# Weight blocks kept in DRAM as bf16 at their first or second load and loaded from there afterwards

### Which function is being tuned?

```python
q, k, v, u = in_proj(rms_norm(xp, g_mix_pre[l]), w_in[l])          # w_in 1024 x 2560
a = band_attn_prompt(q, k, v, att_rel_bias[l])                     # 9 chunks of 64 frames
c = conv_branch(u_ext, w_dw[l], b_dw[l], conv_ln_g[l], conv_ln_b[l])
xp = xp + rms_norm(merge_out(a, c, ..., w_out[l]), g_mix_post[l])  # w_out 1024 x 1024
xp = xp + rms_norm(mem_attn(rms_norm(xp, g_mem_pre[l]), mk, mv, w_mem_q[l], w_mem_o[l]), g_mem_post[l])
xp = xp + rms_norm(sq_relu_mlp(rms_norm(xp, g_ffn_pre[l]), w_ffn_up[l], w_ffn_down[l]), g_ffn_post[l])
# sq_relu_mlp: square(relu(hn @ w_up)) @ w_down, 1024 -> 4096 -> 1024; xs (the running streams) likewise
```

### What was edited?

Every weight block of a group is kept: of w_in in group 1, of the others in group 0 (wk and wv, used once, never). The block, rounded in its ring slot, is stored to a DRAM tensor of the core laid out 128 x 8 x 512; the store is issued behind the second load after its own. Loads of the block in later groups read that copy. A load into a slot waits for the stores that have read the slot, and a load of a copy for its store. The TURNS lists are new (not shown: another interleaving of the same steps on PE, ACT, DVE and SP).

```diff
 TURNS = {
...
 BLOCKS = place_blocks()
+
+KEPT_AT = collections.defaultdict(lambda: 0, q=1, k=1, v=1, ga=1, gb=1, wk=None, wv=None)
...
+    kept_d = {w: nc.dram_tensor("kept_" + w, [128, 8, 512], BF16).ap() for (g, w), *_ in BLOCKS if g == KEPT_AT[w[:2]]}
...
+        kept_sem = [st.enter_context(nc.semaphore("d_kept%d" % i)) for i in range(NSLOT)]
...
         def weight_program():
             pool = Engine(nc.gpsimd)
+            fresh, stores, stored_at = [], [0] * NSLOT, {}
             load = nc.gpsimd.dma_start
+
+            def keep():
+
+                _, w, n, turn = fresh.pop(0)
+                pool.wait_ge(ring_sem[n], 16 * (turn + 1))
+                stores[n] += 1
+                stored_at[w] = n, stores[n]
+                load(out=kept_d[w], in_=ring[n][:]).then_inc(kept_sem[n], 16)
 
             def weights(blocks):
                 for (g, w), n, turn, released in blocks:
                     if released:
                         pool.wait_ge(*at(released[0] + "_ps", *released[1:]))
-                    load(out=ring[n][:], in_=block_source(w)).then_inc(ring_sem[n], 16)
+
+                    if stores[n]:
+                        pool.wait_ge(kept_sem[n], 16 * stores[n])
+                    if w in stored_at:
+                        m, count = stored_at[w]
+                        pool.wait_ge(kept_sem[m], 16 * count)
+                        load(out=ring[n][:], in_=kept_d[w]).then_inc(ring_sem[n], 16)
+                    else:
+                        load(out=ring[n][:], in_=block_source(w)).then_inc(ring_sem[n], 16)
+                    if fresh and fresh[0][0] == BLOCKS.index(((g, w), n, turn, released)) - 2:
+                        keep()
+                    if g == KEPT_AT[w[:2]]:
+                        fresh.append((BLOCKS.index(((g, w), n, turn, released)), w, n, turn))
```

More of the change, by code:

```diff
@@ L1 @@
+import collections
 import numpy as np
@@ L319 @@
 TURNS = {
[27 rows of a table removed]
-    "ACT": [(0, 119), (3, 1), (0, 3), (3, 3), (0, 3), (3, 1), (0, 6), (3, 1), (0, 1), (3, 1), (0, 2), (3, 1), (0, 8),
[20 rows of a table removed]
-    "DVE": [(0, 56), (1, 1), (0, 34), (1, 1), (0, 22), (1, 2), (0, 5), (1, 10), (0, 12), (1, 3), (0, 6), (1, 1),
[19 rows of a table removed]
[27 rows of a table added]
+    "ACT": [(0, 119), (3, 2), (0, 1), (3, 1), (0, 3), (3, 1), (0, 2), (3, 1), (0, 5), (3, 1), (0, 3), (3, 1), (0, 5),
[20 rows of a table added]
+    "DVE": [(0, 34), (1, 1), (0, 18), (1, 1), (0, 58), (1, 1), (0, 4), (1, 1), (0, 3), (1, 10), (0, 12), (1, 3),
[20 rows of a table added]
 }
```

### What does the profiler show before the change?

One profiled execution on the slowest core, in us unless ns is written; L12 is line 12 of the kernel. 1 busy time (PEld: TensorE's weight loads), 2 busy tenths in 40 slices (PEclk: granted clock), 3 DMA queues, 4 the chain that ended last, 5 costly groups with the idle time before them and its releaser, 6 DMA issues.

```text
span 1313.2 us, 20595 instructions; the slowest of 8 cores (1290.8 to 1313.2 us)
## 1 busy us (share of the span) xinstructions
PE 1090.2 (83%) x6748; PEld 538.9 (41%) x6748; DVE 585.3 (45%) x835; ACT 770.9 (59%) x1608; POOL 105.6 (8%) x126
## 2 busy tenths in 40 slices
PE   4859866756987699989989799999787899977895
PEld 2335532333454344434454344444453344433342
DVE  1344865335257543314288542354486514241124
ACT  5564786576368668633378866754388755352333
POOL 2020000000000010100100011101000101110100
PEclk9959966888998799989999889999898999998898
DMA  9999641553993569599989869799984697999982
GB/s 189 181 137 129 115 81 48 74 103 83 165 189 56 85 87 158 98 161 162 157 145 193 137 101 174 134 162 203 222 203 62 106 159 128 154 201 209 141 131 97
DMA packets 153544, 181.22 MB, mean 138 GB/s; under 512 B 20610, under 2 KB 138288, under 8 KB 153408
## 3 DMA queue, kind: packets, MB, share of 16 engines
q0 software_dynamic: 122048, 119.73, 66.0%
q1 hardware_dynamic: 31392, 60.17, 15.7%
HBM read 276.21 MB, written 23.33 MB: 228 GB/s over the span
## 4 chain that ended last, share of the span: by engine, by line
PE 52%; ACT 17%; DMA 15%; issue 9%; DVE 6%; ACTq 1%; another core or an unknown queue 0%; POOL 0%; DVEq 0%; POOLq 0%; SPq 0%
PE p_PB L1033 13%; PE p_PB L787 12%; PE p_PA L787 10%; PE p_PA L793 9%; DMA s_ring<-wdn 6%; DMA s_ring<-wup 4%; DMA s_ring<-w_in 3%; PE p_PA L907 2%; ACT s_P L1181 2%; ACT s_junk L1085 2%; ACT s_junk L1266 2%; PE p_PA L946 1%; PE p_PT L850 1%; ACT s_tCB L1300 1%; ACT s_xnb L1092 1%
## 5 line engine op out<-in xcount | busy, mean ns | idle before, releaser
L787 PE MATMUL p_PB<-s_hnB,s_ring 128*128 128x512 bf16 (+1 forms) x1088 | 252.8, 387 | 14.1 <-DMA s_ring<-wup 12.0
L1033 PE MATMUL p_PB<-s_ring,s_hid 128*128 128x512 bf16 x1024 | 239.3, 390 | 14.6 <-DMA s_ring<-wdn 8.3
L787 PE MATMUL p_PA<-s_UV,s_ring 128*128 128x512 bf16 x768 | 174.9, 389 | 2.8 <-DVE s_UV L1376 1.5
L1599 DVE TENSOR_TENSOR s_acc<-s_acc,p_PB 128x512 f32<-128x512 f32 x96 | 65.2, 687 | 245.3 <-PE p_PB L1033 245.3
L787 PEld LDWEIGHTS p_PB<-s_hnB,s_ring 128*128 128x128 bf16 x1088 | 106.9, 101 | 139.9 <-issue 36.3
L1033 PEld LDWEIGHTS p_PB<-s_ring,s_hid 128*128 128x128 bf16 x1024 | 101.1, 100 | 140.9 <-issue 32.3
L1300 ACT ACTIVATE s_tCB<-p_PB 128x512 f32<-128x512 f32 (+1 forms) x160 | 81.7, 510 | 125.6 <-PE p_PB L787 122.4
L793 PE MATMUL p_PA<-s_ring,s_mixT 128*128 128x512 bf16 x512 | 120.5, 393 | 4.9 <-DVE s_xt L1580 3.0
L787 PEld LDWEIGHTS p_PA<-s_UV,s_ring 128*128 128x128 bf16 x768 | 76.1, 100 | 97.5 <-issue 12.8
L1474 DVE TENSOR_TENSOR s_slab<-s_same,s_wph 128x1152 bf16<-128x1152 bf16 x64 | 84.9, 1351 | 39.4 <-PE p_PA L946 39.2
L850 PE MATMUL p_PT<-s_idb,s_xnb 128*128 128x128 bf16 (+1 forms) x456 | 38.3, 232 | 63.0 <-ACT s_xnb L1092 34.8
(11 more groups left out here) (221 smaller groups left out, 1381.3 us busy)
## 6 DMA issues: line engine op xcount, KB each, us to landing
s_ring<-wup POOLq DMA_DIRECT2D x32, 1024.0 KB, 19.5
s_ring<-wdn POOLq DMA_DIRECT2D x32, 1024.0 KB, 18.3
s_ring<-w_in POOLq DMA_DIRECT2D x20, 1024.0 KB, 17.9
s_xt<-xh SPq DMA_DIRECT2D x16, 512.0 KB, 11.6
s_ring<-w_out POOLq DMA_DIRECT2D x8, 1024.0 KB, 13.3
s_ring<-wq POOLq DMA_DIRECT2D x8, 1024.0 KB, 11.4
s_ring<-wo POOLq DMA_DIRECT2D x8, 1024.0 KB, 14.0
y<-s_xt SPq DMA_DIRECT2D x16, 512.0 KB, 6.5
```

What stands on the lines that cost most here:

```text
L787: m = mm(out[:, 0:n], lhsT=w[:, kc, oc * 128:(oc + 1) * 128], rhs=src[:, kc, c0:c0 + n], start=(kc == 0), stop=(kc == 7))
L1033: m = mm(out[0:r, :], lhsT=hidden(g)[:, (8 * c + kc) % 12, ti * 128:ti * 128 + r], rhs=w[:, kc, :], start=(kc == 0), stop=(kc == 7))
L1599: tt(out=a, in0=a, in1=PB.of["dn", g, c, half, ti][0:r, :], op=ALU.add).then_inc(*up("acc", g, c, half, ti))
```

### How fast was the old version?

| | us |
|---|---|
| median of 3 runs | 1302.27 (1298.1 to 1305.67) |
| profiled execution, own time | 1314.28 |
| its span on the slowest core (core 7) | 1313.2 |
| spans of the other cores | 1290.8 to 1303.4 |
| PE / ACT / DVE / POOL busy | 1090.2 / 770.9 / 585.3 / 105.6 |

### What did the forecast say?

TensorE was taken to bound most of the kernel after the first 350 us, weight loads some stretches. About 16 us of ring waits and 8 us from less queueing and earlier fill work gave -24 us net: 1278 us, range 1257 to 1299.

### What happened to the run time?

New time over old: 0.9924, so faster.

Over ten runs of each the changed kernel took 1292.09 us (1289.02 to 1297.72) and the kernel before 1305.1 us; the ratio is 0.9924, 95% interval 0.9906 to 0.9943, or 9.9 us of 1305. The profiled execution took 1295.11 us beside a span of 1293.8 us on its slowest core.

The account below looks back on a forecast made before the run.

Parts of the forecast that it names:

- the term that the sum left out: Stores of groups 0 and 1: taken as hidden, no cost in the sum; the slow case had 40 us exposed.
- the stores of groups 0 and 1 I take as hidden: About 350 to 750 us, DMA engines already busy: 27 stores at 3.6 us, 97 us of engine-set time, taken as hidden.
- The copies' own price: Later loads on the software queue: 76 loads of copies each take 4.0 us less, 304 us of engine-set time.
- The waits that should go: TensorE's waits for ring blocks, 12.0 + 8.3 us before: about 16 us of them go.
- the view that the blocks set the pace there: Last MLP: 32 matmuls use a block in 6.92 us, its transfer takes 7.6; TensorE idles 18 us, 1150 to 1250 us.
- 8 for less queueing and for the new turns: Full stretches: other transfers queue less, and new turns place fill work earlier; about 8 us less.
- The rival that was named: Stores hold the loads' queue, GpSimd and slots: 27 stores exposing 1.5 us each add 40 us, 1322 us; slower, chance 0.11.

### Why the gain was less than half of what was forecast

The kernel became 9.9 us faster (ratio 0.9924, 0.9906 to 0.9943); 24 us were forecast. Its 1292.09 us lie inside the range that was given, 1257 to 1299 us, which was wide enough to hold the term that the sum left out.

**The main cause.** The copies are worth 23 us, and the 27 stores that make them cost 13 us of it. With the same loads of copies and without the stores the kernel took 0.9823 of the time before. With stores of the same size and form put back that read a tile at rest, so that neither GpSimd's queue nor, for 24 of 27, a ring slot waited on them, it took 0.9927, the change's own time. With the waits put back but only an eighth of the bytes stored it took 0.9812. So the stores cost by their traffic, in a stretch where the loads of groups 0 and 1 need the DMA engines: a float32 block of w_up landed in 15.1 us (median) without the stores, in 19.0 us in the change and in 21.0 us with the stores' traffic alone. Whether the loads lose this time on the DMA engines or at the DRAM was not separated.

**The step that failed** is "the stores of groups 0 and 1 I take as hidden". Their size was right: forecast at 3.6 us of the engine set each, measured at about 3.5. The forecast itself noted that they fall where the DMA engines are already busy (it said 350 to 750 us; they were issued from 148 to 669 us), and then gave them no price. They cost 13 us. Between 350 and 660 us the DMA share was 0.77 with them and 0.62 without, and the same load was issued 12.5 us later at 675 us; that lag stayed, at 15 us, to the end. With the stores' traffic alone TensorE waited 12 us longer for DMA in that stretch than without stores (20.3 against 7.9 us), about the whole cost, because blocks landed late. In the changed kernel only 3 us more show as such waits (10.8 us); how the rest of its loss came about was not separated.

**The copies' own price** was a little better than forecast. 112 float32 loads and the small loads took 0.660 x 1313.2 = 867 us of the engine set on their queue; with 76 of them turned into copies and two stores it was 0.409 x 1278.6 = 523 us. That is 4.6 us less for each copy (4.0 were forecast), so 3.0 us a copy where a float32 load takes 7.6. The stretch from 680 to 1250 us of the changed kernel, whose ring loads are all copies, gives the same: its software queue moved 66.27 MB in 33.5% of 570 us, 3.0 us for each 1.05 MB. At that rate 1.05 MB move at about 350 GB/s. The Trainium skill gives a limit of about 358 GB/s from HBM to one core (page "DMA: Bandwidth & Descriptors", section Specifications), by which such a copy would take an estimated 2.9 us; the traces, with 3.0 us, agree with it.

**The waits that should go, went.** TensorE waited 20.3 us for MLP blocks before and not at all after, and in the last MLP, between 1150 and 1250 us, it idled 1.5 us and not 18. That term, and the view that the blocks set the pace there, held. Of the 24 us the forecast named 16 for these waits and 8 for less queueing and for the new turns. The sum is what the run without stores shows; the division was not tested.

**The new turns** do nothing here that can be measured: stores and copies with the old lists gave 0.9908 (0.9874 to 0.9943). Without any kept block the new lists cost 2.1% (1.0213). Only a part of that lies in the last MLP, where TensorE then idled 24 us of the 100 from 1150 us on and 18 with the old lists: of the 17.6 us between the two profiled spans 11 had been lost by the 91st of the 112 loads, and what in the lists loses them is not shown. With fast loads the lists of before serve as well. The old lists were not run with the copies and without the stores, so what they would do there is open.

**The rival that was named**, a slower kernel at 1322 us because stores hold GpSimd's queue and the ring slots, was right that the stores cost time, but not in size or manner: 13 us over 27 stores are 0.5 us each, not 1.5, and the stores' traffic without those holds costs all of it.

**The question for the next change** is where the stores can go. Nearly all that they cost is there by 675 us, and from then on the DMA share of the changed kernel was 0.49 on the way to 1250 us. Storing in a later group was not tried.

### What carries over to other kernels?

A copy that is kept for later has to be paid for when it is made: price its store by the DMA share of the stretch in which it is issued, not at nothing. Here the share was 0.62 without the stores, and 27 stores of about 3.5 us of the DMA engines each, some 94 us in all, lengthened the kernel by 13 us. A wait of 20 us on the engine that issues the loads may cost nothing; take away the wait and the traffic one at a time before blaming either. A schedule that is fitted to fast loads can lose when it is tried without them, so its test alone says little about its share in the whole change.

### What was not expected of the hardware?

A 1 MB store from one DRAM tensor to another took 5.3 us of the 16 DMA engines in 32 packets, and the same size from 128 partitions of SBUF 3.5 us in 144 packets (both worked out from the shares of the software queue with and without the stores). With 27 of the first kind in place of the second the loads beside them slowed too: w_down blocks landed in 26.8 us (median) and not in 20.0, and the kernel took 1.0333 of the time before in place of 0.9924. What in the larger packets or in the second DRAM side does this was not followed up.
